# Hybrid decoder layer on eight cores: the first expert pick gathered in two parts, and the output weight used unit by unit

**Profile.** One profiled execution on the slowest core, in us unless ns is written; L12 is line 12 of the kernel. 1 busy time (PEld: TensorE's weight loads), 2 busy tenths in 40 slices (PEclk: granted clock), 3 DMA queues, 4 the chain that ended last, 5 costly groups with the idle time before them and its releaser, 6 DMA issues.

```text
span 446.6 us, 5840 instructions; the slowest of 8 cores (440.0 to 446.6 us)
## 1 busy us (share of the span) xinstructions
PE 335.9 (75%) x2280; PEld 213.0 (48%) x2280; DVE 214.1 (48%) x490; ACT 115.6 (26%) x205; POOL 81.2 (18%) x99
## 2 busy tenths in 40 slices
PE   7999999999999999999887285264753444545443
PEld 3776788977887697697464241011211111111110
DVE  2625596231522432312535099999744444434462
ACT  3628741324723645302231032111000000000001
POOL 5000000000000000000007402172852343434100
PEclk9999999999999999999989566685965686686768
DMA  6999568882799999399978999999999999999992
GB/s 186 344 336 307 169 204 229 275 287 98 201 334 340 340 314 340 118 275 338 319 268 236 332 343 340 345 316 343 337 340 339 340 342 343 318 340 332 347 317 91
DMA packets 28991, 130.23 MB, mean 292 GB/s; under 512 B 3586, under 2 KB 3906, under 8 KB 21156
## 3 DMA queue, kind: packets, MB, share of 16 engines
q0 software_dynamic: 9792, 67.11, 44.6%
q1 hardware_dynamic: 17412, 59.89, 41.3%
q10 hardware_dynamic: 1760, 2.85, 2.8%
HBM read 129.55 MB, written 0.29 MB: 291 GB/s over the span
## 4 chain that ended last, share of the span: by engine, by line
PE 49%; DMA 28%; DVE 11%; issue 5%; another core or an unknown queue 3%; POOL 1%; ACT 1%; SPq 1%; POOLq 0%; DVEq 0%; ACTq 0%
DMA gathered<-in_uv_tab,expert 17%; PE bank L816 12%; PE bank L867 11%; PE bank L848 10%; DMA gathered<-in_uv_tab,row_of_u_and_v 6%; PE bank L1117 3%; PE bank L883 3%; PE bank L960 3%; DMA piece_raw<-in_w_pieces 3%; DMA ln_gain_bias_cols<-in_ln_cols 2%; DVE u_products L1443 2%; PE bank L833 1%; PE bank L985 1%; PE bank L892 1%
## 5 line engine op out<-in xcount | busy, mean ns | idle before, releaser
L1117 PE MATMUL bank<-gathered,select 128*64 128x512 f32 x256 | 84.4, 821 | 86.9 <-DVE select L1454 86.7
L548 POOL DMA_INDIRECT gathered<-in_uv_tab,expert x60 | 66.2, 1104 | 321.2 <-DVE expert L1384 225.4
L1443 DVE CUSTOM_DVE_ANT_0 u_products<-gathered,x_rows 128x1024 f32<-128x1024 f32 x64 | 77.0, 1225 | 59.6 <-DMA gathered<-in_uv_tab,expert 58.2
L1117 PEld LDWEIGHTS bank<-gathered,select 128*64 128x64 f32 x256 | 23.0, 188 | 149.0 <-DVE select L1454 100.9
L1130 DVE TENSOR_TENSOR piece_lo<-piece_raw,piece_hi 128x1024 fp32r<-128x1024 f32 x19 | 22.7, 1222 | 38.1 <-ACT piece_hi L569 38.1
L784 ACT ACTIVATE coefficients<-u_dots 128x4 f32<-128x4 f32 x16 | 3.3, 205 | 141.7 <-DVE u_dots L1443 141.7
L848 PE MATMUL bank<-piece_hi,xT_hi 128*128 128x256 f32 x128 | 36.6, 286 | 0.0
L848 PE MATMUL bank<-piece_lo,xT_hi 128*128 128x256 f32 x128 | 36.2, 283 | 0.0
L848 PE MATMUL bank<-piece_hi,xT_lo 128*128 128x256 f32 x128 | 36.2, 283 | 0.0
L867 PE MATMUL bank<-piece_raw,x_ownT 128*64 128x256 f32 x288 | 33.1, 381 | 0.0
L816 PE MATMUL bank<-xT_hi,piece_hi 128*128 128x512 f32 x80 | 31.8, 397 | 0.0
(11 more groups left out here) (252 smaller groups left out, 456.3 us busy)
## 6 DMA issues: line engine op xcount, KB each, us to landing
piece_raw<-in_w_pieces SPq DMA_DIRECT2D x103, 512.0 KB, 12.9
x_rows_raw<-in_x_rows SPq DMA_DIRECT2D x1, 2048.0 KB, 19.5
c_rows<-c_scratch ACTq DMA_DIRECT2D x16, 128.0 KB, 9.1
xT_raw<-in_xT SPq DMA_DIRECT2D x3, 512.0 KB, 10.4
subkeysT<-in_subkeys SPq DMA_DIRECT2D x1, 1024.0 KB, 10.1
gathered<-in_uv_tab,expert POOLq DMA_INDIRECT x60, 26.8
xT_raw<-in_xT SPq DMA_DIRECT2D x2, 256.0 KB, 7.1
piece_raw<-in_w_pieces ACTq DMA_DIRECT2D x2, 256.0 KB, 7.3
```

The source lines that it names most:

```text
L548: pool.indirect_dma_start(out=tiles[n % TILES][:, :], out_offset=None, in_=uv_tab, in_offset=bass.IndirectOffsetOnAxis(ap=place, axis=0)). ...
L1117: mm = pe.matmul(PS[0][half * OWN:(half + 1) * OWN, :], sel[b % 2][:, k - first, :], tiles[n % TILES][:, D + half * HALF:D + (half + 1) * ...
L1443: dve.tensor_tensor_reduce(out=u_junk[n % 2][:, :], in0=tiles[n % TILES][:, 0:D], in1=X1[:, :], scale=1.0, scalar=0.0, op0=ALU.mult, op1=A ...
```

**Starting point.**

| what | value |
|---|---|
| time, median of 3 runs | 448.49 us (447.87 to 467.69) |
| the profiled execution | 448.35 us, span of its slowest core 446.6 us |
| busy PE / DVE / ACT / POOL | 335.9 / 214.1 / 115.6 / 81.2 us |
| moved by DMA | 130.23 MB, mean 292 GB/s |
| of this by the gathers' queue | 67.11 MB |

**Task.**

```python
def mixer_sublayer(x, ...):                       # FoX attention and GLA, in parallel
    ...
    merged = jax.nn.sigmoid(zf) * (fox @ w_br_fox) + jax.nn.sigmoid(zg) * (gla @ w_br_gla)
    return merged @ w_o

def peer_sublayer(x, wq, subkeys, u_tab, v_tab):  # 8 heads, 128 x 128 experts, 16 picks per head
    q = (xt @ wq).reshape(T, PEER_HEADS, 2, PEER_HALF)
    s = jnp.einsum('thpc,hpnc->thpn', q, subkeys).astype(jnp.float32)
    top_s, top_i = lax.top_k(s, PEER_TOPK)
    ...                                           # best 16 of the 256 sums of two halves
    u = u_tab[ic]
    act = jax.nn.gelu(jnp.einsum('cd,chkd->chk', xc, u), approximate=False)
    v = v_tab[ic]
    return jnp.einsum('chk,chkd->cd', act * gcf, v)

x = layer_norm(ALPHA * x + mix, ln1_g[l], ln1_b[l])
x = layer_norm(ALPHA * x + ch, ln2_g[l], ln2_b[l])
```

**Modification.** The output weight is no longer loaded and used by halves of all four units: both halves of a unit follow each other, and each unit's fold is put behind its own chunk. The load of the subkeys, which stood ahead of the own rows and the layer norm's gains and behind a wait for the attention's values, goes behind the last weight piece, and that wait with it. The first head's queries are turned, copied and scored by themselves, on 64 partitions in bank 5, and VectorE finds the first pick of that head in `first_pick`. The second head's first pick comes out of the common scores as before. The first gather becomes two of 64 rows each, both into tile 0.

```diff
-BY_HALVES = ("bf", "wo")
+BY_HALVES = ("bf",)
...
-    "wo2": "wo_fold0 wo_fold1", "wo3": "wo_fold2 wo_fold3 x10", "wq1": "peer_scores0 x1_rows0",
+    "wo0": "wo_fold0", "wo1": "wo_fold1", "wo2": "wo_fold2", "wo3": "wo_fold3 x10", "wq1": "peer_scores0 x1_rows0",
...
                 if n == 2 * AT["wq", 1] + 1:
                     sp.wait_ge(S["piece_used"], KV_END)
-                    sp.wait_ge(S["pv_full"], PAIRS)
-                    sp.dma_start(sk[:, :, :], subkeys).then_inc(S["sk_loaded"], 16)
                     for dst, src in ((XN[:, :], x_own), (ln_cols[:, :, :], ln1_cols)):
                         sp.dma_start(dst, src).then_inc(S["late_loaded"], 16)
                 if n == PIECES - 1:
+                    sp.wait_ge(S["pv_full"], PAIRS)
+                    sp.dma_start(sk[:, :, :], subkeys).then_inc(S["sk_loaded"], 16)
...
+                if n == 0:
+                    for e in range(2):
+                        r = slice(e * OWN, (e + 1) * OWN)
+                        pool.wait_ge(S["idx_made"], e + 1)
+                        pool.indirect_dma_start(out=tiles[0][r, :], out_offset=None, in_=uv_tab,
+                                                in_offset=bass.IndirectOffsetOnAxis(ap=(expert_of_second if e else expert)[0:OWN, 0:1],
+                                                                                    axis=0)
+                                                ).then_inc(tile_loaded[0], 16)
...
+            def first_queries():
+                act.wait_ge(S["qt_full"], 1)
+                act.activation(qT[0][:, 0, :, :], PS[6][:, 0:P].rearrange("p (a t) -> p a t", t=OWN), ACT.Copy
+                               ).then_inc(S["qt_made"], 1)
...
+            def first_scores():
+                pe.wait_ge(S["qt_made"], 1)
+                pe.wait_ge(S["sk_loaded"], 16)
+                for a in range(2):
+                    mm = pe.matmul(PS[5][0:OWN, a * NKEYS:(a + 1) * NKEYS], qT[0][:, 0, a, :], sk[:, a, :],
+                                   start=True, stop=True)
+                mm.then_inc(S["sc_full"], 1)
...
                     if (i, half) == (1, 0):
-                        turn_queries(0, 0)
+                        turn_queries(0, 0).then_inc(S["qt_full"], 1)
+                    if (i, half) == (1, 1):
+                        first_scores()
...
+            def first_pick():
+                dve.wait_ge(S["sc_full"], 1)
+                sc = [PS[5][0:OWN, a * NKEYS:(a + 1) * NKEYS] for a in range(2)]
+                found = [steps.did(dve.max(first_v[:, a, :], sc[a])) for a in range(2)]
+                for a in range(2):
+                    dve.wait_ge(S["dve_step"], found[a])
+                    ins = dve.max_index(first_i[:, a, :], first_v[:, a, :], sc[a])
+                steps.then(ins)
+                steps.then(dve.tensor_copy(first_f[:, :, 0:1], first_i[:, :, 0:1]))
+                dve.scalar_tensor_tensor(out=expert[0:OWN, 0:1], in0=first_f[:, 0, 0:1], scalar=float(NKEYS),
+                                         in1=first_f[:, 1, 0:1], op0=ALU.mult, op1=ALU.add).then_inc(S["idx_made"], 1)
```

More of the change, by code:

```diff
@@ L182 @@
 TILES, TILES_KB, TILE_KB = 14, 64, 8
-PICKED_AT = {(0, 0): 1, (0, 1): 2, (0, 8): 3, (1, 0): 4, (2, 0): 5, (3, 0): 6}
+PICKED_AT = {(0, 0): 1, (0, 1): 3, (0, 8): 4, (1, 0): 5, (2, 0): 6, (3, 0): 7}
 BATCHES = [(group, first, first + 4) for group in range(HEAD_GROUPS) for first in range(0, TOPK, 4)]
@@ L330, in decoder_layer @@
         cand8 = at("candidates_of_8", [P, 8, 8], F32, 22)
+        first_v = at("first_top_values", [OWN, 2, 8], F32, 22.5)
+        first_i = at("first_top_places", [OWN, 2, 8], U32, 22.5625)
+        first_f = at("first_top_places_f", [OWN, 2, 8], F32, 22.625)
+        expert_of_second = at("expert_of_second_head", [OWN, 1], U32, 22.75)
         cleft = at("candidates_left", [P, TOPK * TOPK], F32, 16)
@@ L385, in gathered @@
         def gathered(eng, n):
-            eng.wait_ge(tile_loaded[n % TILES], 16 * (n // TILES + 1))
+            eng.wait_ge(tile_loaded[n % TILES], 16 * (n // TILES + (2 if n % TILES == 0 else 1)))
         def gathered_v(eng, n):
@@ L546, in _ @@
                 place = expert[:, g * TOPK + k:g * TOPK + k + 1]
-                if n < APART:
+                if n == 0:
[6 more added lines that the diff above has]
+                                                ).then_inc(tile_loaded[0], 16)
+                elif n < APART:
                     pool.indirect_dma_start(out=tiles[n % TILES][:, :], out_offset=None, in_=uv_tab,
@@ L624, in evacuate @@
                     if g >= 2:
-                        act.wait_ge(S["qt_full"], g - 1)
+                        act.wait_ge(S["qt_full"], g)
                     act.activation(PQ[g % 2][:, e * COLS:(e + 1) * COLS], bank[:, 0:COLS], ACT.Copy).then_inc(S["copied"], 1)
@@ L750, in extra @@
                 elif name == "peer_scores":
-                    act.wait_ge(S["qt_full"], i + 1)
+                    act.wait_ge(S["qt_full"], i + 2)
                     if i >= 2:
[L753 to L756, removed]
+                        act.wait_ge(S["sc_full"], i)
+                    heads = slice(0 if i else 1, 2)
+                    act.activation(qT[i % 2][:, heads, :, :],
+                                   PS[6 + i % 2][:, 0:COLS].rearrange("p (e a t) -> p e a t", e=2, t=OWN)[:, heads, :, :],
+                                   ACT.Copy).then_inc(S["qt_made"], 1)
+            def first_queries():
+                act.wait_ge(S["qt_full"], 1)
+                act.activation(qT[0][:, 0, :, :], PS[6][:, 0:P].rearrange("p (a t) -> p a t", t=OWN), ACT.Copy
+                               ).then_inc(S["qt_made"], 1)
             def behind(chunk):
+                if ORDER[chunk] == ("wq", 1):
+                    first_queries()
                 for unit in ENDING[chunk]:
@@ L1036, in extra @@
                     for half in range(2):
+                        if X1_BANK[half] == 5:
+                            pe.wait_ge(S["idx_made"], 1)
                         for kk in range(4):
@@ L1046, in extra @@
                     if i >= 2:
-                        pe.wait_ge(S["qt_made"], i - 1)
+                        pe.wait_ge(S["qt_made"], i)
                     if i:
@@ L1050, in extra @@
                     turn_queries(i, 1).then_inc(S["qt_full"], 1)
-                    pe.wait_ge(S["qt_made"], i + 1)
+                    pe.wait_ge(S["qt_made"], i + 2)
                     pe.wait_ge(S["sk_loaded"], 16)
@@ L1308, in extra @@
                 elif name == "peer_scores" and i < ROUTED_FIRST:
+                    if i == 0:
+                        first_pick()
                     route(i)
@@ L1368, in pair @@
                         top_v[:, 1, 0:wide].unsqueeze(1).to_broadcast(shape), ALU.add))
-                dve.wait_ge(S["sc_full"], g + 1)
+                dve.wait_ge(S["sc_full"], g + 2)
                 found = [steps.did(dve.max(top_v[:, a, 0:8], sc[a])) for a in range(2)]
@@ L1383, in route @@
                     done(floated)
-                    dve.scalar_tensor_tensor(out=expert[:, 0:1], in0=top_f[:, 0, 0:1], scalar=float(NKEYS),
-                                             in1=top_f[:, 1, 0:1], op0=ALU.mult, op1=ALU.add).then_inc(S["idx_made"], 1)
+                    r = slice(OWN, P)
+                    dve.scalar_tensor_tensor(out=expert_of_second[:, :], in0=top_f[r, 0, 0:1], scalar=float(NKEYS),
+                                             in1=top_f[r, 1, 0:1], op0=ALU.mult, op1=ALU.add).then_inc(S["idx_made"], 1)
                     done(paired)
@@ L1458, in _ @@
                 normalise(g)
-            dve.wait_ge(S["sc_full"], HEAD_GROUPS)
+            dve.wait_ge(S["sc_full"], HEAD_GROUPS + 1)
             dve.wait_ge(S["x1_made"], 2)
```

**Outcome.** The edit cost 1.2% of the run time.

The changed kernel takes 453.48 us (452.03 to 455.81, four runs) against 448.89 us of the kernel before in the same session: a ratio of 1.0115, 95% interval 1.0087 to 1.0144. It is slower by 1.15%. The profiled execution took 453.72 us; its slowest core, core 1, spans 452.0 us.

The account below looks back on a forecast made before the run. Bound: nearly always busy DMA engines, idle once, and the chain ahead of that hole. First half's issue 231.5 + 0.5 + 1.3 + 1.06 = 234.4 us, as today's whole gather; net 1 us less than 448.5: 447.5 us, range 444.5 to 450.0.

Parts of the forecast that it names:

- the gathers run at the transfer rate to the end: From 237 us the gathers, 67 MB of 130 MB, fill the DMA engines; at most some 4.5 us of idle can be won.
- the way to the normalised tokens: Output weight to normalisation: own rows sooner and unit by unit use hide three units' adds, ending it 1.5 us sooner.
- the scores wait for the subkeys: Before the first expert scores: first head's queries ready at about 228.5 us, subkeys only at 231.5 us.
- the subkeys' landing: Subkeys' load behind all twelve late pieces: landing put at 231.5 us, against about 214.8 before.
- strongest rival: Subkeys land later than 232.5 us and hold TensorE, other queries and both halves: 450.5 us; no chance of its own given.
- second step: At the end of the weights' queue: subkeys land a little ahead of the last bytes, winning 1 to 2 us.
- the way from the landing to the gather: Subkeys' landing to first half's issue: matmul 0.5 us, first MAX8 to place 1.3 us, issue 1.06 us, giving 234.4 us.
- a slip: Other picks, behind extra work on VectorE: about 1 us later, mostly covered by half a megabyte in flight.

Follow-up runs that it names:

- the repeat: Changed kernel with the subkeys loaded right behind the own rows, run once more beside the kernel before on one chip: 445.17 us against 448.28 us, ratio 0.9928.

**Why the prediction was wrong.**

The prediction was 447.5 us, 444.5 to 450.0, practically no change; measured were 453.48 us, a ratio of 1.0115 (1.0087 to 1.0144). That it would stay within 2% held, but the time lies outside the range and on the slower side. The "hole" below is the time in which the DMA engines stand idle between the last weight pieces and the first gathered rows.

**The main cause** is the place of the subkeys' load (1 MB that the first expert scores need), behind the twelve last weight pieces. TensorE stood still for 7.07 us on the slowest core, the first half of the first gather was issued 24.84 us after the output weight's first matmul instead of 22.06, and the transfer engines were idle for 8.3 us of 200 to 262 us instead of 5.2 (both means of eight cores). From there on the gathers keep those engines full, so that the end moves with the hole. What shows it is the one load moved ahead of the twelve pieces, with all else of the change kept: on a chip where the kernel before took 448.28 us, that kernel took 445.17 us, a ratio of 0.9928 (0.9915 to 0.9942) in place of 1.0115. Moving the load behind the pieces in the kernel before, and nothing else, cost 0.63% (0.33 to 0.92%). With the gather left whole and the rest of the change kept, the kernel was slower by 1.04% (0.24 to 1.84%) with the subkeys last, and stood at 0.9994 (0.9965 to 1.0023) with them ahead of the pieces. The last three figures are from the chip on which the kernel before took 453.22 us.

**What held.** That the gathers run at the transfer rate to the end, and that the end moves as their start does, where the kernel before took 448 to 449 us: from the kernel before to the changed one the hole grew by 3.1 us and the time from the output weight to the end by 3.5 us; from the kernel before to the changed one with the subkeys ahead of the pieces both fell by 3.8 us. On the chip of 453.22 us the end moved by only 1.8 us for 3.3 us of hole, with the subkeys' load moved and the gather left whole. That the own rows loaded sooner and the weight used unit by unit shorten the way to the normalised tokens: forecast 1.5 us, measured 1.24 us (11.75 us from the weight's first matmul to the copy of the turned tokens before, 10.51 after, both on core 1). And that the scores wait for the subkeys rather than for the queries: forecast ready at about 228.5 us, the first head's queries were ready at 227.8 us on the slowest core.

**The step that failed is the subkeys' landing.** The forecast took it to be the end of the weights' queue, and that held; but it put that end at 231.5 us, where the mean share of the DMA engines had fallen to 0.57. The load landed at 235.29 us on the slowest core and 232.8 us on the mean of the eight. Counted from the output weight's first matmul, 20.1 us had been forecast, and 22.3 us were measured on the slowest core and 21.3 us on the mean; the other 1.6 us on the slowest core are its later start of that weight (213.04 against 211.44 us). Shorter windows show the queue's end: on the core of the forecast in the kernel before (first two lines), and on the slowest core of the changed kernel (last three).

```profile
231.50:232.00 0.50, 0.50 (x14) 0.50 (x12) 0.13 (x1) 0.00 (x0) 0.00 (x0) 1.00 0.46 188
232.25:232.50 0.25, 0.25 (x9) 0.25 (x6) 0.25 (x3) 0.00 (x0) 0.00 (x0) 1.00 0.04 16
...
232.50:232.75 0.25, 0.00 (x0) 0.00 (x0) 0.00 (x0) 0.00 (x0) 0.00 (x0) 0.50 0.62 262
234.50:234.75 0.25, 0.00 (x0) 0.00 (x0) 0.00 (x0) 0.00 (x0) 0.00 (x0) 0.50 0.08 33
234.75:235.00 0.25, 0.00 (x0) 0.00 (x0) 0.00 (x0) 0.00 (x0) 0.00 (x0) 0.50 0.00 0
```

Already before, the queue's transfers went on to about 232.5 us, 1 us behind the time that the forecast took. After the change the share fell through 0.69 at 232, 0.24 at 233 and 0.10 at 234 us to nothing at 234.75, and the release came at 235.29. A share of 0.10 amounts to 1.6 of 16 engines. By the Trainium skill, "DMA: Bandwidth & Descriptors", section "Why a DMA increments its semaphore by 16 and not by 1", the engines of one transfer finish independently and only the full count says that all data has landed; the trace agrees, with 2.3 us between the share's fall under one quarter, in windows of 1 us, and the release. Before the change this tail cost nothing, as nothing waited for the last piece.

The forecast's strongest rival was that the subkeys land later than 232.5 us and hold TensorE, the other queries and both halves of the gather, at 450.5 us. That is the course that the kernel took, and its price was too low: 2 us above the kernel before, against 4.6 us measured.

**A second step was a wish.** The forecast that the subkeys might land a little ahead of the last bytes, and win 1 to 2 us of the hole, had no row behind it: only two rows of 4 KB stand behind them in the queue. The subkeys took 18.1 to 19.6 us to land on the eight cores, against 6.4 to 10.1 before. What did win on the hole was to have the load ahead of the pieces: the hole shrank by 3.8 us against the kernel before.

**A third was mis-sized, the way from the landing to the gather.** For the matmuls, the pick and the issue 0.5 + 1.3 + 1.06 = 2.9 us was forecast, 3.59 us measured (235.29 to 238.88); the pick and the issue held, the matmuls did not. The granted clock had fallen to 0.5, the level of 1.2 GHz, after TensorE had been idle since 228.4 us: the four matmuls of the first scores took 1.08 us there (235.43 to 236.51) and 0.60 us at 2.4 GHz in the kernel with the subkeys sooner, and the eight of the common scores 1.12 us against 0.66. By the Trainium skill, "TensorE: Matmul & The Clock Gate", section "Part 1: The HAM clock gate (the 'warmup' mystery)", the idle clock is 1.2 GHz; the trace agrees, with 0.50 from 233 us on. The two rows differ by 0.9 us together, of which 0.5 us stands before the first gather: a small part of the loss.

**The split was not free either, but small.** The gather of the first of the other picks went out 4.26 us after the first half (238.88 to 243.14), where the second gather had followed the first in 1.97 us: a slip of 2.3 us, where 1 us had been forecast as mostly covered by the half megabyte in flight. On the slowest core the DMA share fell again, to 0.54 at 245 and 0.66 at 246 us. With the subkeys late the split also brought nothing: the first half went out 3.58 us after their landing, the whole gather without the split 3.44 us after it (means of eight cores), since both wait for the same load. With the subkeys in time the split closed 1.9 us of the hole, measured against the same kernel with the gather whole; the times, 453.74 and 454.05 us, do not resolve that gain.

**What stays open.** About 1.1 us of the 4.6 us lies ahead of the output weight, where the change has no part. In the repeat, the changed kernel with the subkeys sooner began it at 210.4 us and the kernel before at 210.2 us (means of the cores), so the difference of 1.2 us in the first pair of traces looks like that of two executions; this was not tried by itself. The two chips disagreed: the kernel with the subkeys sooner was not told from the one before on the chip of 453.22 us (453.74 us, no interval), and clearly faster on the other. Why the end gave back about half of a shorter hole on the chip of 453.22 us is open too.

**What to carry to other kernels.**

When a load is moved to the end of a queue, expect its landing at the end of the queue's tail (here 2.3 us behind the fall of the mean DMA share under one quarter), not where that share falls; ask who waits for it, and leave last what is wanted last. Here 1 MB that the critical scores need stood behind 6 MB of weights that were not needed before the scores. In a stage bounded by transfers, count the idle windows of the DMA engines. Their sum ordered the kernels as the ends did, but what a microsecond of it is worth has to be measured: the end moved by 3.5 us for 3.1 us and by 3.8 us for 3.8 us where the kernel before took 448 to 449 us, and by 1.8 us for 3.3 us on the chip where it took 453.22 us.

**What the runs showed that was not expected.**

The queue's tail: on the slowest core the mean DMA share fell from 0.99 to 0.24 within 2 us, and then 2.3 us more passed until the load was released; the last transfers ended near 234.75 us. Between the eight cores of one execution the same load landed at 230.2 to 235.3 us, a spread larger than the effect of the whole change, so that one core's rows alone are a poor base for a forecast of the slowest core.

One megabyte ahead of the twelve pieces cost nothing that shows on the way to the first scores: with the subkeys ahead and the rest of the change kept, these scores started 15.0 us after the output weight's first matmul on all eight cores, and with the subkeys last the first head's queries were ready 14.8 us after it. The next 80 matmuls on the query weight took 8.80 us with the subkeys ahead, as before, and 9.94 us with them last, but that is no wait for pieces: the slowest core's granted clock stood at 0.81 from 244 us on, and at 1.00 in the other two.
